# Feed-forward features in three parts instead of two, with weight splits in four rotating blocks

## The edit

The 22 tiles are done in parts of 8, 8 and 6, so a layer has three up stages and three down stages. A unit's weights are split in blocks of 512 columns (of half a part's tiles in a down unit, 512 or 384 columns) that rotate through four places, and the block for product q + 4 is split after product q has released its place. An up unit is four products (two for the gate row, then two for the value row), a down unit two. The gate row's convolution is emitted behind the unit's second product and its silu behind the third; the value row's stays behind the unit's end. The last tile's product with the gate and its splitting (`up_fin`) are emitted behind the first product of the first down unit and behind the weight split that goes with it. The loops over units are unrolled. Eight normed tiles are kept where four rotated. The diff also has a path with other products (`wprod`, `wsum`, `wmix`, `tmake`), which `SEVEN = [(), (), ()]` leaves without a unit.

```diff
-FPARTS = [(0, 12), (12, 10)]
+FPARTS = [(0, 8), (8, 8), (16, 6)]
+SEVEN = [(), (), ()]
 SUB = 1024
+BLOCK = SUB // 2
+RING = 4
+G, A = 1, 0
...
+        def split():
+
+            q = len(split_at)
+            u, i = ring[q]
+            src, j = u["blocks"][i][:2]
...
+            w = BLOCK if u["kind"] == "up" else u["nf"] // 2 * P
+            add("fsplit", raw=src == "raw", slot=u["slot"], off=j * w, j=j, width=w, ring=(q + ring_at) % RING,
+                sub_back=back("sub_done", product_at[q - RING] if q >= RING else wo_done))
+            split_at.append(tally("lo_ready"))
...
+            elif not any(b[0] == "raw" for b in u["blocks"][i + 1:]):
+                load(u["k"] + 2, tally("lo_ready"))
...
+        def product():
+
+            q = len(product_at)
+            u, i = ring[q]
+            src, j, row, half, m, b, first, last = u["blocks"][i]
+            pair = 2 * u["s"] + row
+            fresh = i in ((0, 1, 2) if u["seven"] else (0, 2) if u["kind"] == "up" else (0,))
+            s = dict(ring=(q + ring_at) % RING, lo_back=back("lo_ready", split_at[q]), pair=pair, of=u["kind"], i=i, first=first, last=last,
+                     fm_back=back("fm_read", read_at.get(pair, wo_read)) if fresh else None, after_mod=u["k"] == 1)
...
+            else:
+                n = KD // 2 if u["kind"] == "up" else u["nf"] // 2
+                at_k = i % 2 * n
+                wait = back("alo_ready", alo_at[u["part"], n - 1]) if u["kind"] == "down" and u["a"] == 0 and i == 0 else None
+                s.update(ks=range(at_k, at_k + n), alo_back=wait, by_tile=u["kind"] == "down" and u["a"] == 0 and i == 1)
+                if u["kind"] == "down" and ends and u["part"] == len(FPARTS) - 1 and u["a"] == KD - 1 and i == 1:
+                    s["halved"] = True
+                add("fprod", **s)
+            product_at.append(tally("sub_done"))
...
+        def conv(u, row):
+            pair = 2 * u["s"] + row
+            s = dict(row=row, pair=pair, s=u["s"], a=u["a"], f0=u["f0"], alo_back=back("alo_ready", alo_at.get((u["part"], u["a"] - 2), 0)))
...
+            else:
+                s.update(sub_back=int(u["k"] == 0 and row == G), w_back=None)
+            add("up_conv", **s)
+            read_at[pair] = tally("fm_read")
+            u["read", row] = tally("fm_read")
+
+        def silu(u):
+            add("up_silu", s=u["s"], fm_back=back("fm_read", u["read", G]))
+
+        def fin(u):
+            add("up_fin", s=u["s"], a=u["a"], after_t=any(SEVEN) and u["part"] == 0 and u["a"] >= 4, own=u["a"] == u["nf"] - 1)
+            alo_at[u["part"], u["a"]] = tally("alo_ready")
...
+        while len(split_at) < RING:
+            split()
+        for k, u in enumerate(units[1:], 1):
+            old = units[k - 1]
+            final = ends and k == len(units) - 1
...
+            if old["kind"] == "down":
+                plan.append(down_out(old)[0])
+                read_at[2 * old["s"]] = tally("fm_read")
+            elif old["seven"] or k == 1:
+                conv(old, G)
+                conv(old, A)
+                silu(old)
+            else:
+                conv(old, A)
+            for i in range(len(u["blocks"])):
+                product()
...
+                while len(split_at) < min(len(product_at) + RING, len(ring)):
+                    split()
...
+                if i == (2 if u["seven"] else 0):
...
+                    if old["kind"] == "down":
+                        plan.append(down_out(old)[1])
+                    else:
+                        fin(old)
+                        if u["kind"] == "down" and u["part"] == len(FPARTS) - 1 and not ends:
+                            add("zero", what="down")
...
+                if u["kind"] == "up" and not u["seven"]:
+                    if i == 1:
+                        conv(u, G)
+                    if i == 2:
+                        silu(u)
...
+                def fprod(s):
+
+                    block_waits(s)
+                    if s["alo_back"] is not None:
+                        pe.wait_ge(S["alo_ready"], n("alo_ready", -s["alo_back"]))
+                    wh, wl = ring_of(whi, s["ring"]), ring_of(wlo, s["ring"])
+                    mh, ml = (hhi, hlo) if s["of"] == "up" else (ahi, alo)
+                    ks = s["ks"]
                     if s.get("halved"):
...
+                        for out, o in halves(s["pair"]):
+                            for i, k in enumerate(ks):
+                                c = slice(i * P, (i + 1) * P)
+                                pe.matmul(out, wh[:, c], mh[:, k, o:o + HALF], start=False, stop=False)
+                                pe.matmul(out, wh[:, c], ml[:, k, o:o + HALF], start=False, stop=False)
+                                mm = pe.matmul(out, wl[:, c], mh[:, k, o:o + HALF], start=False, stop=k == ks[-1])
                             mm.then_inc(S["sub_done" if o else "y_acc"], 1)
                         return
-                    feature_tile(2 * s["s"], s["sub"], range(s["sub"] * half, (s["sub"] + 1) * half), P, 0, ahi, alo,
-                                 first=s["sub"] == 0, last=s["sub"] == 1, base=s["sub"] * half,
-                                 made="alo_ready" if s["first"] and s["sub"] else None).then_inc(S["sub_done"], 1)
+                    for i, k in enumerate(ks):
+                        if s["by_tile"]:
+                            pe.wait_ge(S["alo_ready"], n("alo_ready", i + 1 - len(ks)))
+                        c = slice(i * P, (i + 1) * P)
+                        for w, m, a in ((wh, mh, 0), (wh, ml, 1), (wl, mh, 2)):
+                            for out, o in halves(s["pair"]):
+                                mm = pe.matmul(out, w[:, c], m[:, k, o:o + HALF],
+                                               start=s["first"] and i == 0 and a == 0, stop=s["last"] and k == ks[-1] and a == 2)
+                    mm.then_inc(S["sub_done"], 1)
...
+                def fsplit(s):
+                    full = f"raw_full{s['slot']}"
+                    if s["raw"]:
+                        act.wait_ge(S[full], n(full))
+                    else:
+                        act.wait_ge(S["wsum_ready"], n("wsum_ready", s["j"] + 1 - len(SUMS)))
+                    act.wait_ge(S["sub_done"], n("sub_done", -s["sub_back"]))
+                    act.activation(ring_of(whi, s["ring"], s["width"]), block_source(s), ACT.Copy).then_inc(S["hi_ready"], 1)
...
+                def up_fin(s):
+                    if s["after_t"]:
+                        act.wait_ge(S["t_lo"], n("t_lo"))
                     act.wait_ge(S["prod_ready"], n("prod_ready", 1))
+                    act.activation(ahi[:, s["a"], :], va[:, s["s"], :], ACT.Copy).then_inc(S["ahi_ready"], 1)
...
+                def fsplit(s):
+                    dve.wait_ge(S["hi_ready"], n("hi_ready", 1))
+                    w = s["width"]
+                    dve.tensor_tensor(ring_of(wlo, s["ring"], w), block_source(s), ring_of(whi, s["ring"], w).bitcast(F32), ALU.subtract)\
+                       .then_inc(S["lo_ready"], 1)
...
+                def up_fin(s):
+                    if not s["own"]:
                         return
                     dve.wait_ge(S["alo_ready"], n("alo_ready"))
                     dve.wait_ge(S["fm_read"], n("fm_read"))
-                    dve.wait_ge(S["silu_done"], n("silu_done", 1))
+                    dve.wait_ge(S["silu_done"], n("silu_done"))
                     a = va[:, s["s"], :]
                     dve.tensor_tensor(a, a, vg[:, s["s"], :], ALU.mult).then_inc(S["prod_ready"], 1)
                     dve.wait_ge(S["ahi_ready"], n("ahi_ready", 1))
-                    u = ds(n.turn * 2 + s["a"], 1)
-                    dve.tensor_tensor(alo[:, u, :], a.unsqueeze(1), ahi[:, u, :].bitcast(F32), ALU.subtract)\
-                       .then_inc(S["alo_ready"], 1)
+                    dve.tensor_tensor(alo[:, s["a"], :], a, ahi[:, s["a"], :].bitcast(F32), ALU.subtract).then_inc(S["alo_ready"], 1)
```

More of the change, by code:

```diff
@@ L626, in fm_left, with wo_units @@
         return [dict(step=kind + "_out", s=1, a=n - 1, **k), dict(step=kind + "_out2", s=1, a=n - 1, **k)]
-    def first_up(before, **k):
+    def wo_units(n, early, behind, l):
         assert not pending and count["gemm"] == count["split"]
[L631 to L640, removed]
+        unit, over = fm_steps("wo", SUB, dict(l=l))
+        u = unit(0, 0, lag=2)
+        plan.extend(u[:2] + early[:1] + u[3:4] + early[1:])
+        add("zero", what="wo")
+        plan.extend([u[2], u[4]])
+        add("loop", n=n // 2 - 1, body=over(1, 1, 0) + over(0, 2, 1))
+        plan.extend(behind)
+        plan.extend(over(1, n - 1, n - 2))
+        count["unit"] += n
+        return fm_left("wo", n, dict(l=l))
@@ new lines, in build_plan, with tally, back, ffn_blocks @@
+    totals, seen = {}, []
+    def tally(name):
+        for s in plan[len(seen):]:
+            seen.append(s)
+            for x, c in (total([s])).items():
```

(236 more changed lines are left out.)

158 lines of the change are left out of this document (101 added, 57 removed).

## The program it belongs to

```python
def conv_ffn(h, p):
    u = h @ p['w_up']                                   # 1024 -> 2 x 2816
    t = u.shape[1]
    pad = CONV_WIDTH // 2                               # width 3
    up = jnp.pad(u, ((0, 0), (pad, pad), (0, 0)))
    w = p['conv_w']
    u = up[:, 0:t] * w[0] + up[:, 1:t + 1] * w[1] + up[:, 2:t + 2] * w[2] + p['conv_b']
    a, gt = u[..., :D_FF], u[..., D_FF:]
    return (a * jax.nn.silu(gt)) @ p['w_down']

def trunk_layer(x, mod, p, lam_init, rope, ctx):
    ...
    h = rms_norm(x, p['norm_ffn']) * (1.0 + scale_f) + shift_f
    x = x + gate_f * conv_ffn(h, p)
```

## Baseline

| | us |
|---|---|
| median of 3 runs (lowest, highest) | 2509.58 (2508.74, 2510.39) |
| span of the profiled execution | 2509.1 |
| PE busy, share of the span | 2438.6, 97% |
| PE weight loads busy | 2221.7, 89% |
| DVE busy | 1358.1, 54% |
| ACT busy | 976.8, 39% |
| POOL busy | 415.6, 17% |

### Its profile

How to read it: one execution, slowest core, us unless ns; L and a number is a source line. 1 busy time by engine, 2 the same in 40 slices (tenths; PEclk the granted TensorE clock), 3 DMA queues, 4 the chain that set the end, 5 groups by cost and what they waited for, 6 DMA issues and landing times. The chain is left out here.

```text
span 2509.1 us, 42584 instructions
## 1 busy us (share of the span) xinstructions
PE 2438.6 (97%) x16943; PEld 2221.7 (89%) x16943; DVE 1358.1 (54%) x2421; ACT 976.8 (39%) x1724; POOL 415.6 (17%) x350
## 2 busy tenths in 40 slices
PE   8999999999999999999999999999999999999999
PEld 6878977897799999999977799778878999999999
DVE  4675377637755544254456744775476554533452
ACT  5454255424534332133244534453344243322332
POOL 0500022022010221023004001121310112200310
PEclk9999999999999999999999999999999999999999
DMA  8212233321132222322322022322211413222222
GB/s 264 82 34 68 75 118 112 110 83 46 32 118 68 68 83 64 88 67 71 114 93 76 18 82 71 102 90 65 86 35 35 135 51 84 63 76 80 80 63 84
DMA packets 254366, 202.81 MB, mean 81 GB/s; under 512 B 10128, under 2 KB 237442, under 8 KB 254210
## 3 DMA queue, kind: packets, MB, share of 16 engines
q1 hardware_dynamic: 247106, 197.68, 26.2%
q10 hardware_dynamic: 7104, 2.95, 0.4%
HBM read 196.51 MB, written 4.10 MB: 80 GB/s over the span
## 5 line engine op out<-in xcount | busy, mean ns | idle before, releaser
L2238 DVE TENSOR_TENSOR wlo<-raw,whi 128x1024 fp32r<-128x1024 f32 (+4 forms) x284 | 354.4, 1248 | 420.2 <-ACT whi L1847 418.8
L1494 PE MATMUL ps<-hhi,whi 128*128 128x320 f32 x1856 | 423.4, 309 | 2.6 <-DVE scale L2124 1.5
L1847 ACT ACTIVATE whi<-raw 128x1024 fp32r<-128x1024 f32 (+4 forms) x284 | 277.9, 979 | 380.0 <-PE ps L1494 318.4
L1494 PE MATMUL ps<-hlo,whi 128*128 128x320 f32 x1856 | 423.0, 309 | 0.0
L1494 PE MATMUL ps<-hhi,wlo 128*128 128x320 f32 x1856 | 422.8, 309 | 0.0
L1494 PEld LDWEIGHTS ps<-hhi,whi 128*128 128x128 f32 x1856 | 310.1, 188 | 3.7 <-issue 1.8
L1494 PEld LDWEIGHTS ps<-hhi,wlo 128*128 128x128 f32 x1856 | 310.4, 188 | 0.0
L1494 PEld LDWEIGHTS ps<-hlo,whi 128*128 128x128 f32 x1856 | 310.2, 188 | 0.0
L2571 POOL TENSOR_TENSOR rstd<-smean,mhalf 128x4 f32<-128x4 f32 (+3 forms) x96 | 114.2, 1192 | 520.0 <-DVE smean L2299 519.2
L2599 POOL TENSOR_TENSOR va<-va,vg 128x640 f32<-128x640 f32 x40 | 96.7, 2418 | 594.1 <-DVE va L2504 594.1
L2327 DVE TENSOR_REDUCE negmax<-ps 128x1 f32<-128x640 f32 x192 | 151.0, 820 | 61.8 <-PE ps L1678 60.7
(11 more groups left out here) (264 smaller groups left out, 4258.4 us busy)
## 6 DMA issues: line engine op xcount, KB each, us to landing
raw<-in_w_up SPq DMA_DIRECT2D x88, 512.0 KB, 4.9
raw<-in_w_in SPq DMA_DIRECT2D x40, 1024.0 KB, 5.2
raw<-in_w_ada SPq DMA_DIRECT2D x29, 1024.0 KB, 5.2
raw<-in_w_down SPq DMA_DIRECT2D x16, 768.0 KB, 4.8
raw<-in_w_down SPq DMA_DIRECT2D x16, 640.0 KB, 4.4
adaw<-in_w_ada SPq DMA_DIRECT2D x8, 1024.0 KB, 12.7
raw<-in_w_o SPq DMA_DIRECT2D x8, 1024.0 KB, 5.9
raw<-in_w_branch_a SPq DMA_DIRECT2D x4, 1024.0 KB, 6.0
```

Source lines behind the costliest of these rows:

```text
L1494: mm = pe.matmul(out, w[:, sub, c], m[:, kt, o:o + HALF], start=first and i == 0 and a == 0, stop=last and i == len(ks) - 1 and a == 2)
L1847: act.activation(dst(whi), src, ACT.Copy).then_inc(S["hi_ready"], 1)
L2238: dve.tensor_tensor(dst(wlo), src, dst(whi).bitcast(F32), ALU.subtract).then_inc(S["lo_ready"], 1)
```

## Measured

Run time stayed within half a per cent, up by 0.49%.

The changed kernel took 2522.17 us (2520.40 to 2523.08), against 2509.51 before: a ratio of 1.0049, 95% interval 1.0035 to 1.0063. It is slower by 12.7 us. Its profiled execution has a span of 2521.3 us, 12.2 more than that of before. The launch of that same execution took 2523.08 us, 1.8 more than its span, so a span is compared with a span here, and the 2509.1 us of before is one.

What follows compares the result with a forecast made beforehand. The prediction took PE to set the end in the feed-forward stages; waits of 9.8 us in six turns, less 0.7 before, add 9 us, giving 2518 us, 8 in 10 between 2511 and 2523, with 0.80 for slower.

Steps and rivals of the forecast that it cites:

- The units gain nothing, because PE already runs without a gap.: Feed-forward up units: 275 matmuls in 40 us without a gap, so unrolling, smaller blocks and earlier gate row bring PE nothing.
- The last tile is needed 6.2 us after the up stage in a part of 8 and 4.4 us in a part of 6, and is ready at 7.6 and 6.5 us.: Turn from up to down: PE waits some 1.4 us in four turns and 2.1 us in two.
- The terms given for it: Last tile's chain: first down product ends at 3.6 or 2.7 us, split 1.3 or 1.0, product and high part 1.6, low part 0.8.
- A weight split that waits for the first down product stands ahead of the last tile's product on DVE and ACT.: Turn to down: the split waits until 3.6 or 2.7 us, then takes some 1.3 us (half width) or 1.0 (384).
- The sum: 9.8 us of waits, less 0.7, so 9 us more.: All six turns from up to down: PE's waits of 9.8 us, less the 0.7 of before, make the kernel 9 us slower.

## Afterwards

### Why the prediction held, and where it was too low

The main cause of the measured 12.7 us is the turn from the up units to the down units, which now comes six times instead of four and makes PE wait each time. PE's waits for the last tile's remainder went from 0.7 us to 8.9. With 12 and 10 tiles put back, the down units in three blocks of weights and everything else of the change kept, PE did not wait for that tile at all and the kernel took 2509.22 us, as before the change.

- *The units gain nothing, because PE already runs without a gap.* Held: 820 matmuls in 120 us after, one per 0.146 us, and the kernel with only the parts undone is equal to the one before (ratio 1.000, 0.999 to 1.001). Unrolling, four rotating blocks and the mid-unit gate row together neither gain nor cost anything in the total.
- *The last tile is needed 6.2 us after the up stage in a part of 8 and 4.4 us in a part of 6, and is ready at 7.6 and 6.5 us.* Held nearly: it was ready at 7.3 and 6.3 us, so that the waits were 1.2 and 2.0 us where 1.4 and 2.1 were predicted. The terms given for it (first down product, weight split, product with high part, low part) add up to 7.3 and 6.1 us; the 0.3 and 0.4 us above that have no term, and the eight-tile turn measured what the terms give. The size of the part sets when PE needs the tile.
- *A weight split that waits for the first down product stands ahead of the last tile's product on DVE and ACT.* Held in the eight-tile turns, and only in part in the six-tile ones. With the tile's own steps put first, the waits fell to 0 in the former and from 2.0 to 1.7 us in the latter, and the kernel took 2515.45 us. In a six-tile turn the first down product ended before the taps did, so the split ran right behind the taps, from 1228.18 us, and held the tile up by some 0.4 us; most of that wait comes from the finishing chain itself, which takes 6.0 us without any split in it where PE needs the tile after 4.4. The Trainium skill, page "TensorE: Matmul & The Clock Gate", Part 1, under "Architectural detail", says that ACT and DVE take their instructions strictly in order; the trace agrees, since in an eight-tile turn the tile's product started on DVE at 916.93 us behind the split, although its taps were done at 915.63.
- *The sum: 9.8 us of waits, less 0.7, so 9 us more.* The term was nearly right (8.2 us more), but the sum was too low: 9 us against 12.7. Two things that it puts at nothing stand in the trace. First, the clock: at each wait of 2.0 us it fell to half, and 1.7 us of granted clock are missing in the 6 us around it, in each layer. Second, a weight split in the output projection is emitted earlier than before, which raised PE's waits for the merged tiles from 0.6 to 1.7 us in each layer, 2.2 us together. That these two make up the shortfall is not shown: the kernel with only the parts undone has the same longer waits in the projection and still took 2509.22 us.
- *What stays open.* The profiled span grew by 12.2 us: 8.7 of idle time (8.2 + 2.2 of the two waits, less 1.7 of others) and 3.5 of slower matmuls. The clock's share is not the turns' alone. The kernel before has a fall of 1.7 us at the second layer's first norm, which the changed one lacks, and the changed one has 1.7 us more of them in its first 40 us, ahead of the stage that was changed. When the two long waits were filled with 12 matmuls each, the clock stayed up in them and fell in two norm stages instead, and the kernel took 2521.03 us. When the projection's split was put back, the 2.2 us of waits went, but the kernel took 2521.58 us and its trace had further falls of 5.1 us. What decides where the clock falls outside the turns, and what a fall there costs, was not settled.

### What to carry to other kernels

Before a stage is cut into more parts, count the turns and ask at each when the next stage first needs the last tile: here a part of 8 or 6 tiles leaves 6.2 or 4.4 us, where the finishing chain takes 6.0 us alone and 7.3 or 6.3 with a weight split in it. In such a turn put the finishing chain ahead of work that is only needed several products later; that order alone took 5.5 us of waits away here. Where the chain alone is longer than the stretch, as in the part of 6, the order leaves most of the wait. Where PE sets the end, a saved wait of 2 us is not yet a gain of 2 us: look at the granted clock over the whole span as well.

### What the runs showed of the hardware

Short waits of PE differ in what follows them. In single traces the eight-tile waits of 1.2 us left the clock at 1.00, as did the two of 1.7 us in the kernel that put the last tile's own steps ahead of the weight split; the waits of 2.0 us, in the changed kernel and in the one with the projection's weight split put back, were each followed by a stretch at half clock, two matmuls in 0.53 us instead of 0.29. The Trainium skill, page "TensorE: Matmul & The Clock Gate", Part 1, under "What's actually happening", gives the clock two states, 1.2 and 2.4 GHz. The trace agrees: inside a fall the 2 us window is at 0.50, and the windows between 0.50 and 1.00 are those in which it begins or ends.

Falls also come and go where nothing was changed. In the first 40 us, with the same matmuls in the same order, the kernel before had windows of 10 us at 0.83 and 0.83, the changed kernel 0.83 and 0.66, and the kernel with 12 and 10 tiles put back a single one at 0.83.

POOL's product of gate and value took 2.41 us at the median before and 1.57 after, for the same 128 x 640 elements; PE does not wait for it, and the cause is open.
